# Forget-gate decay of a 16-head attention: accumulated by TensorE products in place of padded query and key rows

## The edit

The padded tiles, the copy of the cumulative sums, their 16 DMAs and the semaphores of both go. Each query and key tile is evicted in one piece of 128 rows, that is two heads, into one of 16 further slots of inT, and a head's scores are products over its 64 rows. The decay is added in PSUM: five more float32 products per head, each of a broadcast column of the log forget gates with a constant matrix. Four of them have 128 columns, the last has 256. For key j and query i they add up to the sum of the log gates from j+1 to i, plus, above the diagonal, terms which the mask removes. Two products that made the cumulative sums as rows go as well.

```diff
-        inT = at("inT", [P, 20, T], F32, work_at)
-        qk_pad = at("qk_pad", [P, 4, 4, T], F32, work_at + 20480)
+        inT = at("inT", [P, 36, T], F32, work_at)
...
-            eng.wait_ge(s_sp, 2)
-            for half, p0 in ((0, 64), (1, 0)):
-                for c in (half, 2 + half):
-                    own.do(eng.memset(qk_pad[p0:p0 + 64, :, c, :], 0.0))
-                eng.memset(qk_pad[p0:p0 + 1, :, half, :], 1.0).then_inc(pad_done, 1)
-            eng.wait_ge(cum_dve, 1)
-            for h in range(FOX_HEADS):
-                t, half = h // 2, h % 2
-                if t >= 4:
-                    eng.wait_ge(at_s, 2 * (t - 4) + 2)
-                eng.dma_start(qk_pad[64 - 64 * half:65 - 64 * half, t % 4, 2 + half, :], cumT[h:h + 1, :])\
-                    .then_inc(s_row[t % 4], 16)
...
-                    t, c = (s - 16) // 2, 2 * (s % 2)
-                    if t == 0:
-                        eng.wait_ge(pad_done, 2)
-                    if t >= 4:
-                        eng.wait_ge(at_s, 2 * (t - 4) + 2)
-                    for half in range(2):
-                        rows64 = slice(64 * half, 64 * half + 64)
-                        inst = eng.activation(qk_pad[rows64, t % 4, c + half, :], bank[s % 4][rows64, 0:T], ACT.Copy,
-                                              scale=64 ** -0.5 if c == 0 else 1.0)
-                    inst.then_inc(bank_free, 1)
+                    eng.activation(inT[:, 4 + s, :], bank[s % 4][:, 0:T], ACT.Copy, scale=64 ** -0.5 if s % 2 == 0 else 1.0)\
+                        .then_inc(bank_free, 1)
...
-                own.did(eng.tensor_copy(cumT[:, :], bank[7][0:FOX_HEADS, 64:64 + T]))
...
-                mm(bank[7][:, 32:48], C("ones"), sp[:, 1, 0, 0:16], start=True, stop=True)
-                mm(bank[7][0:FOX_HEADS, 64:64 + P], sp[:, 1, 0, 16:32], C("gt"), start=True, stop=True)
-                mm(bank[7][0:FOX_HEADS, 64 + P:64 + T], sp[:, 1, 1, 16:32], C("ntri"), start=True, stop=True).then_inc(s_cum, 1)
+                mm(bank[7][:, 32:48], C("ones"), sp[:, 1, 0, 0:16], start=True, stop=True).then_inc(s_cum, 1)
...
-                t, half = i // 2, i % 2
-                eng.wait_ge(s_row[t % 4], 32 * (t // 4 + 1))
-                q, k = qk_pad[:, t % 4, half, :], qk_pad[:, t % 4, 2 + half, :]
-                mm(b[:, 0:P], q[:, 0:P], k[:, 0:P], start=True, stop=True)
-                return mm(b[:, P:3 * P], q[:, P:T], k, start=True, stop=True)
+                t, p0 = i // 2, 64 * (i % 2)
+                q, k = inT[p0:p0 + 64, 20 + 2 * t, :], inT[p0:p0 + 64, 21 + 2 * t, :]
+                f = [sp[:, 1, tt, 16 + i:17 + i] for tt in range(TT)]
+                mm(b[:, 0:P], q[:, 0:P], k[:, 0:P], start=True, stop=False)
+                mm(b[:, 0:P], C("tri"), f[0].to_broadcast([P, P]), start=False, stop=False)
+                mm(b[:, 0:P], f[0].to_broadcast([P, P]), C("ntri"), start=False, stop=True)
+                mm(b[:, P:3 * P], q[:, P:T], k, start=True, stop=False)
+                mm(b[:, P:2 * P], f[0].to_broadcast([P, P]), C("gt"), start=False, stop=False, skip_group_check=True)
+                mm(b[:, 2 * P:3 * P], f[1].to_broadcast([P, P]), C("ntri"), start=False, stop=False, skip_group_check=True)
+                return mm(b[:, P:3 * P], C("tri"), f[1].to_broadcast([P, T]), start=False, stop=True)
```

More of the change, by code:

```diff
@@ L188, in build @@
         seg_m = at("seg_m", [P, 6, 384], F32, a2_at + 22528)
-        cumT = at("cumT", [FOX_HEADS, T], F32, a2_at + 31744)
         fox_p = at("fox_p", [P, 4, 384], F32, work_at + 8192)
@@ L275, in build @@
         cum_dve = sem("cum_dve")
-        pad_done = sem("pad_done")
-        s_row = [sem(f"s_row{i}") for i in range(4)]
         conv_done = sem("conv_done")
```

## The program it belongs to

```python
def fox_group(q, k, v, f_raw, fox_f_bias):
    q = q.reshape(b, l, FOX_HEADS, FOX_HEAD_DIM) * (FOX_HEAD_DIM ** -0.5)   # 16 heads of 64
    log_f = jax.nn.log_sigmoid(f_raw.astype(jnp.float32) + fox_f_bias.astype(jnp.float32))
    cum = jnp.transpose(jnp.cumsum(log_f, axis=1), (0, 2, 1))
    for i in range(l // Q_BLOCK):                                           # 2 blocks of 128 queries
        qs, qe = i * Q_BLOCK, (i + 1) * Q_BLOCK
        s = jnp.einsum('bqhd,bkhd->bhqk', q[:, qs:qe], k[:, :qe]).astype(jnp.float32)
        s = s + cum[:, :, qs:qe, None] - cum[:, :, None, :qe]
        mask = (qs + jnp.arange(Q_BLOCK))[:, None] >= jnp.arange(qe)[None, :]
        p = jax.nn.softmax(jnp.where(mask, s, -jnp.inf), axis=-1)
        outs.append(jnp.einsum('bhqk,bkhd->bqhd', p.astype(v.dtype), v[:, :qe]))
```

## Where the time went without the edit

| | before |
|---|---|
| median of 3 runs | 3334.03 us (3331.86 to 3335.26) |
| the profiled execution | 3335.26 us, its span 3333.6 us |
| PE (TensorE matmul) busy | 3214.4 us, 96% of the span |
| PEld (weight load) busy | 2933.6 us, 88% |
| DVE (VectorE) busy | 2010.8 us, 60% |
| ACT (ScalarE) busy | 1374.0 us, 41% |
| POOL (GpSimd) busy | 64.3 us, 2% |
| chain that ended last | PE 89%, DVE 7%, ACT 2%, issue 1% |
| mean granted clock of TensorE | 0.987 |

### One profiled run, no edit

One profiled execution on the slowest core, in us unless ns is written; L12 is line 12 of the kernel. 1 busy time (PEld: TensorE's weight loads), 2 busy tenths in 40 slices (PEclk: granted clock), 3 DMA queues, 4 the chain that ended last, 5 costly groups with the idle time before them and its releaser, 6 DMA issues.

```text
span 3333.6 us, 52860 instructions
## 1 busy us (share of the span) xinstructions
PE 3214.4 (96%) x20964; PEld 2933.6 (88%) x20964; DVE 2010.8 (60%) x2828; ACT 1374.0 (41%) x1305; POOL 64.3 (2%) x85
## 2 busy tenths in 40 slices
PE   6999988999999999999999999999897899999998
PEld 6898888999889898989999898899776889999896
DVE  4666559899646455555555555597655555555554
ACT  4465343476333343333333344434344433333333
POOL 1000000000100000000000000000000000000000
PEclk9999999999999999999999999999998999999999
DMA  5433444456755565555556554454342455555553
GB/s 190 175 141 127 164 160 145 175 212 235 236 195 202 196 204 198 196 202 195 201 193 233 189 200 179 154 189 152 139 164 101 160 190 182 188 187 188 189 189 126
DMA packets 85817, 603.55 MB, mean 181 GB/s; under 512 B 10040, under 2 KB 10064, under 8 KB 14416
## 3 DMA queue, kind: packets, MB, share of 16 engines
q1 hardware_dynamic: 77184, 562.07, 47.3%
q0 software_dynamic: 6224, 23.23, 2.6%
q10 hardware_dynamic: 2304, 16.78, 1.3%
HBM read 583.13 MB, written 18.89 MB: 181 GB/s over the span
## 4 chain that ended last, share of the span: by engine, by line
PE 89%; DVE 7%; ACT 2%; issue 1%; DMA 0%; POOL 0%; DVEq 0%; SPq 0%; POOLq 0%; ACTq 0%
PE bank L1470 15%; PE bank L1471 15%; PE bank L1472 15%; PE bank L1495 13%; PE bank L1496 13%; PE bank L1497 13%; DVE w_lo L870 2%; PE bank L1748 2%; ACT w_hi L512 1%; PE bank L1558 1%; PE bank L1522 1%; DVE tmp L1034 1%; DMA raw<-stream_dram 0%; ACT junk_late L553 0%; DVE top_i L1148 0%
## 5 line engine op out<-in xcount | busy, mean ns | idle before, releaser
L870 DVE TENSOR_TENSOR w_lo<-raw,w_hi 128x2048 fp32r<-128x2048 f32 x532 | 1219.3, 2292 | 1010.9 <-ACT w_hi L512 1010.0
L512 ACT ACTIVATE w_hi<-raw 128x2048 fp32r<-128x2048 f32 x532 | 1018.4, 1914 | 904.9 <-PE bank L1497 839.6
L1470 PE MATMUL bank<-a_hi,w_hi 128*128 128x256 f32 x4544 | 1298.9, 286 | 12.6 <-DVE w_lo L870 9.7
L1471 PE MATMUL bank<-a_lo,w_hi 128*128 128x256 f32 x4544 | 1287.0, 283 | 0.0
L1472 PE MATMUL bank<-a_hi,w_lo 128*128 128x256 f32 x4544 | 1286.8, 283 | 0.0
L1470 PEld LDWEIGHTS bank<-a_hi,w_hi 128*128 128x128 f32 x4544 | 873.0, 192 | 19.4 <-issue 10.0
L1471 PEld LDWEIGHTS bank<-a_lo,w_hi 128*128 128x128 f32 x4544 | 873.3, 192 | 0.7
L1472 PEld LDWEIGHTS bank<-a_hi,w_lo 128*128 128x128 f32 x4544 | 873.0, 192 | 0.0
L1495 PE MATMUL bank<-w_hi,a_hi 128*128 128x512 f32 x1728 | 679.2, 393 | 4.3 <-DVE a_lo L1403 3.4
L1496 PE MATMUL bank<-w_lo,a_hi 128*128 128x512 f32 x1728 | 675.6, 391 | 0.0
L1497 PE MATMUL bank<-w_hi,a_lo 128*128 128x512 f32 x1728 | 675.4, 391 | 0.0
(11 more groups left out here) (264 smaller groups left out, 1610.6 us busy)
## 6 DMA issues: line engine op xcount, KB each, us to landing
raw<-stream_dram SPq DMA_DIRECT2D x532, 1024.0 KB, 4.8
gates_scratch<-stage ACTq DMA_DIRECT2D x16, 1024.0 KB, 4.6
gbuf<-gates_scratch POOLq DMA_DIRECT2D x30, 512.0 KB, 5.7
x<-x_dram SPq DMA_DIRECT2D x2, 1024.0 KB, 6.7
mem<-mem_dram POOLq DMA_DIRECT2D x1, 2048.0 KB, 11.1
wide<-wide_dram POOLq DMA_DIRECT2D x2, 1024.0 KB, 5.8
out_dram<-x SPq DMA_DIRECT2D x2, 1024.0 KB, 4.1
keys<-keys_dram POOLq DMA_DIRECT2D x1, 1024.0 KB, 6.0
```

The costliest lines, as they stand in the source:

```text
L512: eng.activation(w_hi[k % SPLIT][:, :], raw[:, k % RAW, :], ACT.Copy).then_inc(hi_done, 1)
L870: eng.tensor_tensor(w_lo[k % SPLIT][:, :], raw[:, k % RAW, :], w_hi[k % SPLIT][:, :].bitcast(F32), ALU.subtract).then_inc(split_done, 1)
L1470: mm(o, hi[:, ks], act_t[0][:, kt, :], start=kt == 0, stop=False)
L1471: mm(o, hi[:, ks], act_t[1][:, kt, :], start=False, stop=False)
```

## A guess before measuring

TensorE was taken to bound the kernel where the change acts: 21.6 - 0.4 (dropped products) - 1.9 (waits) - 0.8 (clock) = 18.5 us slower, 3352.5 us, 8 times in 10 within 3347 to 3358 us.

## Measured

The kernel now needs 0.85% more time.

| | before | after |
|---|---|---|
| median | 3333.40 us (4 runs) | 3360.61 us (4 runs, 3359.84 to 3367.35) |
| ratio to before | | 1.0085 (95% interval 1.0069 to 1.0100) |
| the profiled execution | 3335.26 us, span 3333.6 us | 3361.25 us, span 3359.3 us |
| PE busy | 3214.4 us | 3242.0 us |
| ACT busy | 1374.0 us | 1366.7 us |

The changed kernel is slower by 27.2 us (medians; their quotient is 1.0082, and the ratio in the table is taken from the single runs). The spans of the profiled executions differ by 25.7 us. The forecast was 18.5 us slower, 3352.5 us, with a range from 3347 to 3358 us.

The account below looks back on a forecast made before the run.

Parts of the forecast that it names:

- What bounds the kernel there: Between 236 and 262 us, heads under way: TensorE busy for all 26.00 us; work taken off ScalarE, GpSimd, DMA queues off path.
- The added products: Scores of each head on TensorE: five more products cost 4 x 0.23 + 0.43 = 1.35 us, over 16 heads 21.6 us.
- The step that failed: 64 rows in place of 128: Query-key products of each head: halving the contraction to 64 rows saves no columns; no cost was counted.
- What the waits absorb: TensorE's waits for VectorE to read the bank, 3.96 and 0.58 us: shortened by 1.35 and 0.58 us, 1.9 us together.
- The clock: After the 3.96 us wait: lower clock costs 1 to 2 us; half of it, 0.8 us, given back.
- the dropped cumulative products: On TensorE: the two dropped products give back about 0.4 us.

## Afterwards

### Why the prediction was wrong on the size

The direction was right. The size was not: the kernel became 27.2 us slower (3333.40 to 3360.61 us), and 18.5 us were forecast. The main cause of the slowdown is 2.11 us more on TensorE in each of 16 steps (a step goes from one head's scores to the next's): 1.32 us of it are the five added products, which the forecast had, and 0.79 us are changes between products over 128 and over 64 rows, which its sum lacked.

- **What bounds the kernel there.** The forecast said that TensorE bounds the steps with the heads' scores and that work taken off ScalarE, GpSimd and the DMA queues is worth nothing. That held but for one place, the long wait of TensorE for VectorE (below). Without the decay products, with all that work removed, the kernel took 3335.80 us against 3332.22 us, so the removed work did not even pay for two changes of rows a head.
- **The added products.** Forecast: 4 x 0.23 + 0.43 = 1.35 us a head. With all products over 128 rows a step took 8.16 us against 6.84 us before, 1.32 us more. This term was right, and the broadcast operands and the accumulation cost nothing beyond it, as the forecast assumed.
- **The step that failed: 64 rows in place of 128.** The forecast said only that halving the contraction saves no columns, and priced it at zero. In the changed kernel a head's products go from 128 rows to 64, back, to 64 and back. At each change the weights of the next product are not loaded behind the running one; the loads start together with their own products. It costs 0.79 us a head for four changes (8.95 us a step against 8.16 us with all products over 128 rows), 0.20 us each, or 12.6 us over 16 heads. With the two 64-row products put side by side a step took 8.56 us, so two changes less saved 0.39 us; with those two products alone it took 7.22 us against 6.84 us, so two changes cost 0.38 us. Three comparisons give one price. The Trainium skill, TensorEngine Tiling (Array Packing), Key Properties, says that a change of the tiling mode, not merely of the tile, drains TensorE. The trace agrees if weights of 64 rows select such a mode: 0.20 us at each change between 128 and 64 rows, and nothing between two products over 64 rows. That they do is our reading; no run set the mode by itself. The kernel before shows a like picture where weights of 128 columns and of 64 columns follow each other, all over 128 rows:

```profile
304.16 0.62 PEld L1558 LDWEIGHTS bank<-fox_t,v 128*64 128x64 f32 x4 [0.17 <-issue]
304.95 0.19 PEld L1470 LDWEIGHTS bank<-a_hi,w_hi 128*128 128x128 f32 x1 [0.17 <-issue]
```

```profile
304.16 0.86 PE L1558 MATMUL bank<-fox_t,v 128*64 128x256 f32 x4
304.95 0.38 PE L1470 MATMUL bank<-a_hi,w_hi 128*128 128x256 f32 x1
305.18 0.28 PE L1471 MATMUL bank<-a_lo,w_hi 128*128 128x256 f32 x1
```

Both loads start with their products. From the start of L1558 to that of L1471 it is 1.02 us, where the columns alone come to 0.78 us (two records of 256 columns at 0.22 us, two of 128 at 0.11 us, and L1470 at 0.12 us, by the distances elsewhere). So a like cost comes with a change of columns, and the profile before already held it.

- **What the waits absorb.** Forecast: 1.9 us of waiting given back. The idle time of TensorE ahead of the scores fell from 4.54 us (3.96 and 0.58) to 1.38 us, that is by 3.16 us. Of this 2.11 and 0.58 us are the longer steps. The other 0.5 us come from ScalarE, which the forecast had put off the path. VectorE holds the bank there: ahead of its reading of the scores come a reciprocal of 3.35 us and two normalised tiles, and ahead of those its half of the split of a weight unit (w_lo), which waits for ScalarE's half (w_hi). ScalarE's eviction of a query or key tile stands ahead of that, in two pieces before (first two lines) and in one after:

```profile
282.07 0.77 ACT L633 ACTIVATE qk_pad<-bank 64x256 f32<-64x256 f32 x2 [0.16 <-PE bank L1472]
282.86 1.91 ACT L512 ACTIVATE w_hi<-raw 128x2048 fp32r<-128x2048 f32 x1
```

```profile
294.44 0.38 ACT L609 ACTIVATE inT<-bank 128x256 f32<-128x256 f32 x1 [2.93 <-PE bank L1446]
294.72 1.90 ACT L495 ACTIVATE w_hi<-raw 128x2048 fp32r<-128x2048 f32 x1
```

The scores of the head before started at 281.87 and 294.33 us, so w_hi starts 0.99 us behind them before and 0.39 us after, and w_lo, which waits for it, 2.94 and 2.33 us (284.81 and 296.66 us). The late scores came 11.84 us behind them before (293.71) and 11.28 us after (305.61). The kernel without the decay products agrees: its wait fell by 0.83 us, to 3.13 us, though its step was only 0.38 us longer.

- **The clock.** Forecast: 0.8 us given back. The clock did not fall behind the shorter wait, which gave back the whole of about 1.7 us (the step behind the long wait took 9.37 us from 293.71 to 303.08 us, an undisturbed one 7.72 us).

The sum over the stretch of the heads: 16 x 2.11 = 33.8 us, less 3.16, 1.7 and about 0.3 us of the dropped cumulative products, is 28.6 us. The trace has 27.9 us: the first product with the expert keys, which comes just after, starts at 500.9 us in place of 473.0 us. Later parts, where no changed code runs, add 1.5 us (longer waits for the split weights, 11.2 us in place of 9.7) and take back 2.8 us and then 0.8 us. At the 2.8 us both kernels wait 3.37 us for the same tile, and only the kernel before goes on at the lower clock:

```profile
2432.00:2440.00 8.00, 7.66 (x23) 6.11 (x24) 3.83 (x6) 2.68 (x5) 0.00 (x0) 0.64 0.67 254
```

```profile
2461.20:2469.20 8.00, 7.83 (x35) 6.50 (x36) 3.75 (x7) 4.43 (x6) 0.00 (x0) 1.00 0.65 246
```

The first line is the kernel before, the second the changed one, in the same stage (window, length, busy us and records of PE, PEld, DVE, ACT, POOL, then granted clock, DMA share, GB/s): 0.64 against 1.00. This is one execution of each, so whether the change has a part in what the later parts add and take back stays open; the forecast had no term for it.

### What to carry to other kernels

On a path bound by TensorE, count the changes between weights of 128 and 64 rows beside the columns: here each cost 0.20 us in float32, nearly as much as a product of 128 columns (0.22 us). Put products with the same number of rows side by side, or keep the padding if it is free elsewhere; padding with zeros to 128 rows cost TensorE nothing and spared it these changes. An engine with much idle time can still stand ahead of a wait: ScalarE's shorter eviction was worth 0.5 us at one wait. Moving work from idle DMA queues and engines into products on the busiest engine costs its full price (1.32 us a head here), less only what fits into waits that were already there, and what the clock gives back behind them.

### What the runs showed of the hardware

- A 64-row weight load is about as long as one of 128 rows (0.29 us against 0.30 us for two). Where the rows change it starts together with its product, and there the time is lost. The Trainium skill, TensorE: Matmul & The Clock Gate, section LDWEIGHTS (loading the stationary operand), says that the time of a load goes by its columns and not by the contraction, and these loads agree.
- A change between weights of 128 and 64 columns is not free either: in the kernel before, four records over 64 columns and the product behind them took 1.02 us where their columns come to 0.78 us.
- Behind a wait of 1.38 us in this stretch the products kept the 2.4 GHz level (clock 1.00 from 305.60 to 308.80 us). Behind one of 2.15 us two float32 products of 128 columns were 0.43 us apart in place of 0.22 us, clock 0.53, and behind one of 1.76 us the clock was 0.56 from 303.30 to 311.00 us. Elsewhere a wait of 3.37 us was followed by either level, in two executions. So a wait that shrank from 2.15 us to 1.38 us, by steps 0.79 us longer, also gave 1.7 us back by the clock.
